# Where a chunk's normed result is transposed: a move on TensorE and ScalarE in a hybrid decoder layer

**Trace summary.** One profiled execution on the slowest core, in us unless ns is written; L12 is line 12 of the kernel. 1 busy time (PEld: TensorE's weight loads), 2 busy tenths in 40 slices (PEclk: granted clock), 3 DMA queues, 4 the chain that ended last, 5 costly groups with the idle time before them and its releaser, 6 DMA issues.

```text
span 1762.7 us, 27954 instructions; the slowest of 8 cores (1746.9 to 1762.7 us)
## 1 busy us (share of the span) xinstructions
PE 1514.7 (86%) x8404; PEld 686.3 (39%) x8404; DVE 826.2 (47%) x1459; ACT 698.8 (40%) x1323; POOL 414.2 (24%) x387
## 2 busy tenths in 40 slices
PE   2349999968999995999994999996999999889995
PEld 1233444433434442344442344443545444434442
DVE  2245566553666561756662655753333222212245
ACT  3524555543565552555552555553222111101122
POOL 4103343332333341433342333432000000000011
PEclk9759999987999997999997999997999999989998
DMA  9923565597655587656679455667130521561156
GB/s 194 205 65 98 147 163 149 148 199 110 162 154 143 149 190 132 159 141 156 152 177 175 123 150 145 164 158 151 28 48 1 103 96 48 108 114 48 48 186 226
DMA packets 130954, 234.20 MB, mean 133 GB/s; under 512 B 11227, under 2 KB 50011, under 8 KB 130794
## 3 DMA queue, kind: packets, MB, share of 16 engines
q1 hardware_dynamic: 89822, 193.01, 39.8%
q0 software_dynamic: 40992, 39.41, 16.5%
HBM read 182.74 MB, written 89.79 MB: 155 GB/s over the span
## 4 chain that ended last, share of the span: by engine, by line
PE 62%; DMA 12%; DVE 11%; issue 7%; ACT 5%; POOL 2%; SPq 1%; DVEq 0%; ACTq 0%; POOLq 0%
PE PJ L491 22%; PE PJ L499 8%; DMA ring<-w_in 5%; PE CU L550 4%; PE CU L734 2%; PE PJ L734 2%; PE SN L734 2%; DVE yln L1083 2%; DVE st L1155 2%; ACT GR L911 2%; PE NUM L499 2%; DMA xt<-xp 2%; PE CU L499 2%; DMA xr<-xp 2%; POOL sm L1287 2%
## 5 line engine op out<-in xcount | busy, mean ns | idle before, releaser
L491 PE MATMUL PJ<-ring,hnT 128*128 128x512 bf16 (+1 forms) x2272 | 553.8, 388 | 59.6 <-DMA ring<-w_in 59.4
L491 PEld LDWEIGHTS PJ<-ring,hnT 128*128 128x128 bf16 (+1 forms) x2272 | 215.6, 101 | 314.2 <-issue 105.5
L1073 DVE SCALAR_TENSOR_TENSOR Css<-Css,decb,CU 128x512 f32<-128x512 f32 x256 | 180.0, 745 | 85.5 <-PE CU L550 83.8
L1063 DVE SCALAR_TENSOR_TENSOR Cst<-Cst,decb,CU 128x512 f32<-128x512 f32 x256 | 179.5, 743 | 72.4 <-PE CU L544 71.1
L1282 POOL TENSOR_SCALAR to<-to 128x512 f32<-128x512 f32 x64 | 95.6, 1494 | 473.8 <-ACT to L816 473.8
L874 ACT ACTIVATE Cbf<-Cst,decb 128x512 bf16<-128x512 f32 x256 | 177.1, 716 | 18.4 <-DVE Cst L1061 18.4
L499 PE MATMUL PJ<-hnT,ring 128*128 128x512 bf16 (+1 forms) x728 | 162.0, 377 | 7.2 <-ACT qT L816 7.2
L1267 POOL CAST Csb<-Css 128x2048 bf16<-128x2048 f32 x64 | 120.8, 1887 | 0.0
L911 ACT ACTIVATE GR<-zs,sm 128x512 f32<-128x512 f32 x64 | 46.2, 722 | 185.1 <-POOL sm L1287 185.1
L499 PEld LDWEIGHTS PJ<-hnT,ring 128*128 128x128 bf16 x728 | 69.6, 100 | 93.4 <-issue 16.9
L1285 POOL TENSOR_TENSOR zs<-to,zs 128x512 f32<-128x512 f32 x64 | 80.9, 1264 | 69.0 <-ACT zs L816 69.0
(11 more groups left out here) (251 smaller groups left out, 2005.5 us busy)
## 6 DMA issues: line engine op xcount, KB each, us to landing
Css<-sC SPq DMA_DIRECT2D x64, 1024.0 KB, 10.2
C_s<-Css SPq DMA_DIRECT2D x64, 1024.0 KB, 7.1
ring<-w_in POOLq DMA_DIRECT2D x28, 1024.0 KB, 27.7
yTs<-ysp SPq DMA_DIRECT2D x32, 512.0 KB, 6.7
xt<-xp SPq DMA_DIRECT2D x16, 512.0 KB, 8.4
ysp<-yTb SPq DMA_DIRECT2D x16, 512.0 KB, 2.6
xr<-xp SPq DMA_DIRECT2D x16, 512.0 KB, 5.4
y_p<-xo SPq DMA_DIRECT2D x16, 512.0 KB, 3.4
```

What stands on the lines that cost most here:

```text
L491: ins = e.matmul(out=b[0:nt(t), :], lhsT=hnT[:, kc, c0:c1], rhs=w[:, kc, :], start=(kc == 0), stop=(kc == 7))
L1063: e.scalar_tensor_tensor(out=cst[:, dc, :], in0=cst[:, dc, :], scalar=decb[:, 4 * c + h:4 * c + h + 1], in1=CU[n % 2][:, :], op0=ALU.mult, ...
L1073: e.scalar_tensor_tensor(out=cst[:, dc, :], in0=cst[:, dc, :], scalar=decb[:, dcol:dcol + 1], in1=CU[n % 2][:, :], op0=ALU.mult, op1=ALU.a ...
```

**Old kernel.**

| what | value |
| --- | --- |
| time, median of 3 runs (lowest, highest) | 1764.94 us (1763.26, 1889.15) |
| the profiled execution: its time | 1764.23 us |
| its span, first to last instruction of the slowest core | 1762.7 us |
| spans of the 8 cores | 1746.9 to 1762.7 us |
| TensorE busy, share of the span | 1514.7 us, 86% |
| TensorE's mean granted clock on that core | 0.946 |

**Task.**

```python
s = einsum('bhtd,bhsd->bhts', q, k) * w_intra                # scores
num = einsum('bhts,bhsv->bhtv', s, v) + w_inter * einsum('bhtd,bhdv->bhtv', q, C)
den = sum(s) + w_inter * einsum('bhtd,bhd->bht', q, n)
h = num / max(abs(den), exp(-m_t))
C_new = decay * C + einsum('bhsd,bhsv->bhdv', kw, v)         # kw = k * w_state
...
h = (h - mu) * rsqrt(var + EPS) * mh_norm_g                  # per head
y_mlstm = sigmoid(o) * h * silu(z_m)
```

**Change tried.** In each chunk c of a head the transposes of chunk c-1's result move on TensorE from between the keys' and the values' tokens to behind the scores of chunk c, and their copies on ScalarE from ahead of the values' copy to behind the tanh of o. The first pair of sample products moves behind the key transposes. In the E tile of heads 1 to 3 the transposes of chunk 16 move behind the scores, those of the E tile before behind the z tokens, and their copies behind the tanh and behind the Silu. The table of the bank's users follows. The copy of z in the E tile gets a wait for `act_GRE`, a count that ScalarE itself has raised ahead of it. Nothing is added or taken away in work.

```diff
--- before.py
+++ after.py
@@ -343,12 +343,11 @@
     for h in range(NH):
         pj(("q", h, 4, 0), "D", ("q", h))
         pj(("k", h, 0), "A", ("k", h))
-        if h > 0:
-            tp(("y", h - 1, 16))
         pj(("v", h, 0), "A", ("v", h))
         tp(("k", h, 0))
         pj(("o", h, 0), "A", ("o", h))
         if h > 0:
+            tp(("y", h - 1, 16))
             tp(("y", h - 1, 0))
         pj(("z", h, 0), "A", ("z", h))
         for c in range(1, 17):
@@ -356,10 +355,10 @@
                 for fc in range(4):
                     pj(("q", h, c // 4, fc), "A", ("q", h))
             pj(("k", h, c), "A", ("k", h))
+            pj(("v", h, c), "A", ("v", h))
+            tp(("k", h, c))
             if c > 1:
                 tp(("y", h, c - 1))
-            pj(("v", h, c), "A", ("v", h))
-            tp(("k", h, c))
             pj(("o", h, c), "A", ("o", h))
             pj(("z", h, c), "A", ("z", h))
     tp(("y", NH - 1, 16))
@@ -638,14 +637,15 @@
             tokens("k", h, 0)
             if h > 0:
                 chunk_update(h - 1, 16, 2)
-                y_transpose(h - 1, 16)
             tokens("v", h, 0)
             k_transpose(h, 0)
             tokens("o", h, 0)
+            scores(h, 0)
+            if h > 0:
+                y_transpose(h - 1, 16)
+            tokens("z", h, 0)
             if h > 0:
                 y_transpose(h - 1, 0)
-            scores(h, 0)
-            tokens("z", h, 0)
             mlstm_E(h)
             e.wait_ge(act_pj, pj_read(("v", h, 0)))
             chunk_update(h, 0, 0)
@@ -656,13 +656,13 @@
                     features("q", h, c // 4, fc)
             tokens("k", h, c)
             chunk_update(h, c - 1, 2)
+            tokens("v", h, c)
+            k_transpose(h, c)
+            sample_update(h, c, 0)
+            tokens("o", h, c)
+            scores(h, c)
             if c > 1:
                 y_transpose(h, c - 1)
-            tokens("v", h, c)
-            sample_update(h, c, 0)
-            k_transpose(h, c)
-            tokens("o", h, c)
-            scores(h, c)
             sample_update(h, c, 2)
             tokens("z", h, c)
             mlstm(h, c)
@@ -843,8 +843,6 @@
             if h == 0:
                 e.wait_ge(dve_wcol, 1)
             copy_out(("k", h, 0), kwE[:, :], 80, func=AF.Copy, scale=wcol[0:80, h:h + 1])
-            if h > 0:
-                y_out_T(h - 1, 16)
             copy_out(("v", h, 0), vE[:, :], 80, func=AF.Copy)
             k_out(h, 0)
             if h > 0:
@@ -853,8 +851,12 @@
                 e.wait_ge(pool_G, CH(h - 1, 16))
             copy_out(("o", h, 0), to[0:80, :], 80, func=AF.Tanh, scale=0.5)
             if h > 0:
+                y_out_T(h - 1, 16)
+            if h > 0:
+                e.wait_ge(act_GRE, h)
+            copy_out(("z", h, 0), GE[:, :], 64, func=AF.Silu)
+            if h > 0:
                 y_out_T(h - 1, 0)
-            copy_out(("z", h, 0), GE[:, :], 64, func=AF.Silu)
             mask_v(h, 1)
             cast(h, 1, 0)
             cast(h, 1, 1)
@@ -889,7 +891,6 @@
             if c > 1:
                 cast(h, c, 0)
                 cast(h, c, 1)
-                y_out_T(h, c - 1)
             copy_out(("v", h, c), vt[c % 2][:, :], func=AF.Copy)
             cast(h, c, 2)
             k_out(h, c)
@@ -899,6 +900,8 @@
             else:
                 e.wait_ge(pool_G, CH(h, c) - 1)
             copy_out(("o", h, c), to[:, :], func=AF.Tanh, scale=0.5)
+            if c > 1:
+                y_out_T(h, c - 1)
             copy_out(("z", h, c), zs[:, :], func=AF.Silu)
             if c < 16:
                 mask_v(h, c + 1)
```

**Estimate beforehand.** TensorE, busy 1514.7 of 1762.7 us, was taken as the bound, so only its standing still or low clock could be won: 1764.2 - 34.1 - 4.4 - 12.9 + 0.8 = 1713.6, so 1714 us, range 1700 to 1732.

**After the run.** Faster: a run takes 3.5% less time than it did.

The changed kernel takes 1701.9 us in the median (lowest 1700.0). Against 1765.3 us before, that is a ratio of 0.965, with a 95% interval of 0.963 to 0.967: 3.5% faster. The forecast was 1714 with a range of 1700 to 1732. So the sign and the range held, and the gain, 63 us, was larger than the 51 that I had added up. The profiled execution took 1702.28 us (span 1700.7).

The account below looks back on a forecast made before the run.

Parts of the forecast that it names:

- The stall in 48 chunks: TensorE's transposes in 48 chunks: the wait of about 0.71 us for yln falls away, 34.1 us in all.
- my bound above: Upper bound for the chunks' stall: neighbours start up to 0.1 us early, so up to 5 us more over 48 chunks.
- What is late next: Ahead of a chunk's scores: some 0.4 us left after the key copy where there was 0.64, thinner but no wait.
- The copies behind the tanh: ScalarE's four copies, 1.12 us, hide in idle time with 1.1 us to spare; uncovered, they would delay later work one for one.
- Keys in chunks 5, 9, 13: Key transposes in these chunks: their bank is freed a chunk earlier, so 4.4 us of TensorE waits go.
- SyncE: Spills wait for copies ending about 4 us later; cost nothing to 0.3 us of a DMA queue with slack.
- The head boundary: Spill and C_p issued later: o weights land 4.5 us earlier, z weights 4.3, so 12.9 us over three boundaries.
- my bound of 15.6: Upper bound for the gain at the three head boundaries, from o weights landing up to 5.2 us earlier.
- That the boundaries give nothing: Rival at the head boundaries: only 34.1 + 4.4 - 0.8 us come off, giving 1726.5 us; chance 0.14.
- that the wait moves to the scores: Rival in the chunks: a later key copy gives back half of each 0.71 us, 17 us, so 1731 us; chance 0.12.
- A lower clock under denser work: Rival on TensorE: clock 0.97 eats the whole gain; at 0.90 it costs 168 us, giving 1882 us; chance 0.04.
- E tile's transposes, 0.8 us: E tile's four transposes move behind the z tokens, out of a DMA wait: 0.27 us each head, 0.8 us cost over three.

Follow-up runs that it names:

- e6: Changed kernel with ScalarE's four copies of a chunk put behind the gate (GR) instead of behind the tanh: 1712.6 us, ratio 0.974 to the kernel before.
- e1: Changed kernel with the E tile kept in its old order, so only the transposes in the chunks move: 1715.4 us, ratio 0.976 to the kernel before.
- e3: Kernel before plus one SyncE wait holding back the spill and C_p store until the next head's o tokens are read: 1743.5 us, ratio 0.992.
- e2: Changed kernel with the chunks put back in their old order, so only the E tile's move stays: 1744.0 us, ratio 0.992 to the kernel before.
- e8: Changed kernel with the chunk's transposes only behind the values' tokens, ahead of the key transposes, copies behind the values' copy: 1848.5 us, ratio 1.051 to the kernel before.
- e11: Changed kernel with only the q and k loads for the head after next moved behind the next head's E tile: 1694.1 us, ratio 0.963.
- e10: Changed kernel with o and z loads at chunk 16, spill and C_p held until z is read, q and k loads behind next E tile: 1684.3 us, 0.958.

**Why the prediction was right, and where not.**

*The stall in 48 chunks: right in mechanism, too small.* I took off the 0.71 us that the profile puts down as wait; the row gives 0.85 between the same two operations, and the 0.86 from Silu to Silu agrees. Over 48 chunks that is 41 us in place of 34.1. The difference is the overlap of neighbours, which my bound above named and my sum left out: a wait is counted from the modelled end of the matmul before, but the next one would have started ahead of that end. In the row it starts 0.14 us ahead (346.54 against 345.85 plus 0.83), where I had up to 0.1, so the 6.7 us more are above my bound of 5.

*What is late next: nothing, as said, with more margin than said.* I had 0.4 us left ahead of the scores; it is still 0.64 (350.22 to 350.86). The step that was off is the end of the key copy: I let the values' copy, the third cast and the key copy follow each other with their full row times, but the row shows each next one starting 0.1 us before the end of the last (starts 348.53, 349.02 and 349.63), and that is the 0.2 us.

*The copies behind the tanh: right.* ScalarE is idle for 1.19 us ahead of the Silu; I had 1.1. The clause on what an uncovered copy would cost ("one for one") was wrong: e6 moved 1.12 us into the row, and 0.10 us a chunk came out at the scores in the mean, with 9 us in all at the projections of q.

*Keys in chunks 5, 9, 13: right.* The 4.4 us are gone. The stretches that hold chunks alone gained 43 us, and e1 by itself 43, against 38.5 in the sum (34.1 and 4.4).

*SyncE: right.* Its waits for `yTb` grew, and no row of TensorE waits for it. From 195.6 us in 16 waits they went to:

```profile
SPq L1358 <- ACT yTb L839: 285.1, 16, 24.6
```

*The head boundary: right in mechanism, its second term too small.* For o I took 4.5 us earlier, and the three boundaries show 4.7, 5.4 and 4.2. The step that failed is the second, z "7.8 us behind" o and so the wait between "about as before": it is 6.7 behind (7.2 and 7.0 at the other two, before 8.5, 8.0 and 8.9), and that wait fell from 4.34 to 2.43. I let spill and `C_p` come in for the last 2 us, and let the queue run at the 0.134 MB/us of the earlier trace rows. The spill and `C_p` are in fact issued at 391.3 and 391.7, one microsecond ahead of the z tokens at 392.4, and the queue ran faster. DMA queues of the change, 370.2 to 385.7 us (packets, MB, share of 16 engines), to be laid beside the earlier trace rows:

```profile
q0 software_dynamic: 1318, 1.33, 66.6%
q1 hardware_dynamic: 677, 1.32, 34.4%
```

and from 385.7 to 392.4:

```profile
q0 software_dynamic: 1023, 1.03, 108.4%
```

In the second stretch that is 1.03 MB in 6.7 us, 0.154 MB/us. e3 ties this to the stores: with their later issue alone, 1.19, 1.10 and 1.16 MB took 7.6, 7.1 and 7.4 us between o and z. Yet before, too, the queue had those stretches to itself (the earlier trace rows begin there), so why it is faster stays open. In the total the boundaries gave 18.8 us, above my bound of 15.6, which I had made for o alone. e2 and e3 had 14.5 and 15, within it.

By the Trainium skill ("DMA: Bandwidth & Descriptors", "Queues, rings and completion order") the queues take turns at each DMA engine. e3 agrees as far as a kernel can show it: one wait on SyncE, with nothing else moved, gave the boundaries their whole gain.

*The rivals.* That the boundaries give nothing is refuted by e2 and e3; that the wait moves to the scores, by the 0.64 us ahead of them and by the view that has no idle time before them. A lower clock under denser work: TensorE is busy for 59.77 of 60 us in the same stretch of a head as in the earlier trace rows, at the full granted clock. Behind the first boundary the clock is also back sooner: 0.98 from 396 to 405, where before it was still 0.51 from 408 to 421. My range had such a gain "behind a shorter pause", but the second boundary's pause is shorter as well, and there it is the other way: 0.50 from 651 to 659, where before it was 0.95 from 686.5 to 690.5. The rows, the last one of the kernel before:

```profile
230.00:290.00 60.00, 59.77 (x330) 26.06 (x327) 40.56 (x75) 33.99 (x66) 23.21 (x19) 1.00 0.69 162
...
396.00:405.00 9.00, 7.20 (x39) 3.34 (x40) 4.08 (x10) 3.94 (x10) 3.10 (x2) 0.98 1.06 235
...
651.20:659.20 8.00, 8.00 (x33) 3.40 (x33) 4.26 (x10) 3.81 (x9) 3.10 (x2) 0.50 1.04 243
...
686.50:690.50 4.00, 4.00 (x26) 2.12 (x26) 2.52 (x5) 1.20 (x2) 3.10 (x2) 0.95 1.11 159
```

This fits why the head behind the first boundary gained 13.2 us and the next one 10.1. Like with like (from z to the next loads), heads with the clock back early gained 12.1 us (245.4 to 233.3), and with the clock back late 11.2 (246.5 to 235.3).

The Trainium skill's rule of a 13/16 clock ("TensorE: Matmul & The Clock Gate", "Seeing it yourself") is not borne out by this profile, now that all eight cores leave out the pauses: mean granted clocks of 0.942 to 0.955, as before. But the level occurs in this case. In e6's profile cores 2 and 3 ran at a granted clock of 0.81 from 150 to 350 us and at 1.00 from 450 to 650, while cores 0 and 1 of the same die had 1.00 in the first stretch too, with TensorE as busy (197.9 of the 200 us). So it was not the whole die, and how dense the work is did not decide it alone. Core 2:

```profile
150.00:350.00 200.00, 197.38 (x917) 81.66 (x934) 111.65 (x204) 96.87 (x186) 62.22 (x48) 0.81 0.50 132
```

*E tile's transposes, 0.8 us:* no run isolates it.

**What to carry to other kernels.**

Where an engine that sets the pace waits for a result that is not needed soon, put the consumer behind work whose data are long there, but follow every user of the shared bank: one step further on (behind the scores) the change won 63 us, one step too few (e8) lost 90. A consumer's move also moves the stores behind it, and at a place where everything waits for loads the stores' bytes may be worth a quarter of the gain or more (15 us in e3, 19 of 62 in the rows of the change); one wait on the store's own queue gives that part by itself. Count a stall by the distance between its neighbours' starts, with and without it, rather than by the wait that the list shows.

**What the runs showed of the hardware.**

Short pauses can cost twice. In e8 TensorE stood for 1.75 us in each of 60 chunks, between stretches of dense matmuls. Behind 24 of these pauses eight matmuls took 2.8 to 3.6 us in place of 1.90; in the chunk shown the granted clock was 0.73 in the 3.2 us behind the pause, between the levels of 1.2 and 2.4 GHz. Behind the other 36, as long, they took 1.90. Together that goes with about 46 us more busy time from the same instructions. The 0.71 us stalls of the kernel before left the clock at 1.00.

The list of waits can be silent on a wait: in e6 the scores had 18.1 us of idle time under "issue" while, in the chunk shown, the key copy that they need ended 0.25 us ahead of them.

With other loads behind it on the queue, TensorE started on a block only when the queue had moved more than that block. When it started on the first block of 1.05 MB, the queue had moved 1.33 MB, as before the change (1.35 MB), in 15.5 us in place of 20.2; at the second, 2.36 MB in place of 2.10. Whether the blocks overlap in the queue isn't shown. In e11, with only two loads, it was 1.24 MB at the first block, and in e10 some 2 us passed ahead of z in which almost nothing moved, so a delay behind the last bytes may be much of it.
